# Attention scores of both head groups through one PSUM tile, the second group computed later in the turn

## The chip, the cores and the metric

The kernel runs on one core of a Trainium2 chip. A core has five engines with a queue each, which work side by side and meet through semaphores: TensorE (PE, matrix products; its weight loads are shown apart as PEld), VectorE (DVE), ScalarE (ACT), GpSimd (POOL) and SyncE (SP, which here issues most of the transfers). Products land in PSUM, in banks of 512 float32 per partition; everything else is worked on in SBUF, 128 partitions wide. The metric is the device time of one execution in microseconds (us).

## The reference

One encoder layer over 1024 frames of width 1024, in float32: an RMS norm, one large projection, two branches (sliding-window attention and a Mamba-2 scan), a gated merge and an output projection.

```python
def window_attention(q, k, v, q_gain, k_gain, sinks):
    ...
    scores = jnp.einsum('bclkgd,bcmkd->bckglm', q, k_band).astype(jnp.float32) * (HEAD_DIM ** -0.5)
    ...
    scores = jnp.where(valid, scores, -jnp.inf)
    sink = sinks.astype(jnp.float32).reshape(1, 1, ATTN_KV_HEADS, Q_PER_KV, 1, 1)
    m = jnp.maximum(jnp.max(scores, axis=-1, keepdims=True), sink)
    p = jnp.exp(scores - m)
    probs = p / (jnp.sum(p, axis=-1, keepdims=True) + jnp.exp(sink - m))
    o = jnp.einsum('bckglm,bcmkd->bclkgd', probs.astype(v.dtype), v_band)
    return o.reshape(b, s, ATTN_WIDTH)

def ssd_mixer(xbc, dt_raw, conv_w, conv_b, dt_bias, a_log, d_skip):
    ...
    a_cs = jnp.cumsum(dt * a, axis=2)
    seg = a_cs[:, :, :, None] - a_cs[:, :, None, :]
    decay = jnp.exp(jnp.where(causal, seg, -jnp.inf))
    ...
```

There are 16 attention heads of 64 (4 key heads with 4 query heads each), 32 scan heads in 4 groups, chunks of 64 frames, and a window of 128.

## The kernel before, in words

The program has three blocks. Block 1 normalises x, splits it into a high and a low part (X0) and computes the projections: q, k, v, the scan's inputs and gates go to DRAM. Block 3 does the two output projections, the merge and the last projection. The change is in block 2, a loop of 8 turns (`Fori(0, NT)` with index j), each for 128 frames of time.

In a turn PE does two kinds of work. The first is eight `half_unit` calls: each is 24 products of 128x512 (`matmuls`, L152) of a weight unit that has nothing to do with the attention; they are the rest of the projection z and g, and they are laid between the small steps as filler. The second is the turn's own small steps: `x_rows` (transposes of the scan's input), `scores`, `probs_T` (transposes of the probabilities), `b_rows_and_cb`, `attend`, `diag`, `off` and `new_state`. The other engines work on what these leave: DVE takes row maxima (`maxima`), normalises (`normalise`) and multiplies; ACT takes exponentials (`exps`, `decay`), copies results out of PSUM (`take_half`, `probs_out`) and prepares weights (`high`); POOL makes the low part of the weights (`low`) and `x_dd`. The order on each engine is the order in which the code calls these functions; an instruction that waits holds everything behind it on its engine.

PSUM has two tensors of four banks, F and M. In block 2, `F2` (F's banks 2 and 3) takes the filler, `O` is F's banks 0 and 1, `S` is M's banks 0 and 1, `Tb` is M's banks 2 and 3. `scores(0)` computes heads 0 to 7 into S, `scores(2)` heads 8 to 15 into O, one right behind the other. `maxima(r)` adds a mask and takes the maxima of four heads, a chain of four operations of which each waits for the one before; `exps(r)` is four exponentials of 128x128, each with a row sum. O is written again by `attend`, S by `b_rows_and_cb`, which waits until all four `exps` have ended.

The transfers of a turn are issued by SP in its own order. `csb`, 2 MB broadcast from `cs_d` (L680), is issued late in the turn before, and `causal(g)` on DVE works on it; `sc_done` counts 2 for each `scores`, `probs_ready` 1 for each `exps`, `norm_ready` 1 for each half of `normalise`. Before the loop PE waits for `pair_free[0]` and `pair_free[1]`, by which ACT says that it has taken the last results of block 1 out of F's banks 0, 1 and 2, 3.

Of the kernel before, what the change touches and what calls it, by code (L numbers as in the profile page):

```python
# [17 lines left out]
P = 128  # L18
# [57 lines left out]
def build(nc, a, out):  # L76
    f32, f32r = mybir.dt.float32, mybir.dt.float32r
    ALU, ACT, AX = mybir.AluOpType, mybir.ActivationFunctionType, mybir.AxisListType
# [18 lines left out]
    with root:  # L97
# [3 lines left out]
        def sems(*names):  # L101
            return [root.enter_context(nc.semaphore(n)) for n in names]
# [399 lines left out]
        def _(pe):  # L502
# [142 lines left out]
        (sc_done, xr_done, pt_done, pv_done, brt_done, cb_done, yd_done, yg_done, st_done) = sems(  # L645
            "sc_done", "xr_done", "pt_done", "pv_done", "brt_done", "cb_done", "yd_done", "yg_done", "st_done")
        (step2, negm_ready, sinkm_ready, norm_ready, xdt_ready, cbm_ready, wT_ready, y_taken,
         state_ready, yout_ready, ncs_ready, seg_ready) = sems(
            "step2", "negm_ready", "sinkm_ready", "norm_ready", "xdt_ready", "cbm_ready", "wT_ready",
            "y_taken", "state_ready", "yout_ready", "ncs_ready", "seg_ready")  # L650
        (probs_ready, sinke_ready, pT_ready, brow_ready, oT_ready, dec_ready, half_taken) = sems(
            "probs_ready", "sinke_ready", "pT_ready", "brow_ready", "oT_ready", "dec_ready", "half_taken")
        (xd_ready, xdd_ready, sdec_ready) = sems("xd_ready", "xdd_ready", "sdec_ready")
# [39 lines left out]

        @block.tensor
        def _(pe):
            pe.wait_ge(pair_free[0], 23)
            pe.wait_ge(pair_free[1], 22)
            with nc.tensor.Fori(0, NT) as j:
                def at(n, k):
# [2 lines left out]

                def scores(r0):

                    to = (S, O)[r0 // 2]
                    for c in range(4):
                        for u in range(2):
                            for half in range(2):
                                last = nc.tensor.matmul(to[64 * half:64 * half + 64, u, c * P:(c + 1) * P],  # L709
                                                        qs[64 * u:64 * u + 64, 2 * r0 + c, 64 * half:64 * half + 64],  # L710
                                                        ks[64 * u:64 * u + 64, r0 // 2, 64 * half:64 * half + P], start=True, stop=True)
                    last.then_inc(sc_done, 2)
# [48 lines left out]
                def half_unit(h):  # L761
                    n = h // 2
                    if h % 2 == 0:
                        pe.wait_ge(w_hi, at(4, B2 + n + 1))
                        pe.wait_ge(w_lo, at(4, B2 + n + 1))
                    pe.wait_ge(half_taken, at(8, h + 1))
                    matmuls(F2[:, h % 2, :], (B2 + n) % 2, X0, h % 2).then_inc(unit_done, 1)
# [6 lines left out]
                x_rows(0)  # L774
                x_rows(1)
                scores(0)
                scores(2)
                half_unit(0)
                half_unit(1)
                pe.wait_ge(norm_ready, at(4, 2))  # L780
                pe.wait_ge(xdt_ready, at(4, 2))
# [41 lines left out]
        def _(dve):  # L823
# [4 lines left out]
            for j in ch.loop(nc.vector.Fori, NT, 4 * 3 + 2 * 2):  # L828
                def at(n, k):
                    return j * n + k  # L830
# [4 lines left out]

                def maxima(r):

                    bank = (S, O)[r // 2][:, r % 2, :].rearrange("p (c m) -> p c m", c=4)

                    ch.link(nc.vector.tensor_scalar(bank[0:CH, :, 0:CH], bank[0:CH, :, 0:CH],  # L840
                                                    C("pad_mask")[0:CH, ds(j, 1)], None, ALU.add))
                    h4 = slice(4 * r, 4 * r + 4)
                    ch.link(nc.vector.tensor_reduce(stat[:, 0, h4], bank, AX.X, ALU.max))
                    ch.link(nc.vector.scalar_tensor_tensor(stat[:, 1, h4], stat[:, 0, h4], -1.0,
                                                           rq_sb[:, ds(j, 1), h4].rearrange("p a h -> p (a h)"), ALU.mult, ALU.mult))
                    nc.vector.tensor_tensor(negm[:, h4], stat[:, 1, h4], stat[:, 5, h4], ALU.min).then_inc(negm_ready, 1)

                def sink_shift(b):
                    h8 = slice(8 * b, 8 * b + 8)
                    dve.wait_ge(negm_ready, at(4, 2 * b + 2))  # L850
                    nc.vector.tensor_tensor(stat[:, 3, h8], C("sinks")[:, h8], negm[:, h8], ALU.add).then_inc(sinkm_ready, 1)
# [46 lines left out]
                maxima(0)  # L898
                maxima(1)
                sink_shift(0)  # L900
                dve.wait_ge(sc_done, at(4, 5))
                maxima(2)
                maxima(3)
                sink_shift(1)
                x_dt(0)
                x_dt(1)
                normalise(0)
                dve.wait_ge(cs_in, at(16, 16))
                causal(0)
                causal(1)  # L910
                normalise(1)
                dve.wait_ge(cb_done, at(1, 1))
                nc.vector.tensor_tensor(cbm[:], S[:, 1, :].rearrange("p (g l) -> p g l", g=GROUPS),
# [34 lines left out]
        def _(act):  # L948
            act.sem_inc(half_taken, 2)
            act.wait_ge(ncs_ready, 1)  # L950
            with nc.scalar.Fori(0, NT) as j:
                def at(n, k):
                    return j * n + k

                def exps(r):
                    act.wait_ge(negm_ready, at(4, r + 1))
                    for c in range(4):
                        h = 4 * r + c
                        last = nc.scalar.activation(probs[:, r, c, :], (S, O)[r // 2][:, r % 2, c * P:(c + 1) * P], ACT.Exp,
                                                    bias=negm[:, h:h + 1], scale=rq_sb[:, ds(j, 1), h:h + 1].rearrange("p a h -> p (a h)"),  # L960
                                                    accum_out=stat[:, 2, h:h + 1])
                    last.then_inc(probs_ready, 1)
# [496 lines left out]
```

## Time and profile before

| what | value |
|---|---|
| time, median of 3 runs | 1455.8 us (1455.62 to 1456.41) |
| the profiled execution | 1455.8 us, its span 1454.0 us |
| PE busy | 1419.9 us, 98% of the span |
| DVE, ACT, POOL busy | 718.9, 547.7, 466.9 us |
| block 2 (turns 1 to 8) | from about 547 us to about 1074 us of the span |
| one turn from the second on | 65.2 us |

In the rows further down, the columns of a timeline are the start in us from the span's start, the duration in us, engine, line, operation, what is written and read, shapes and count, and in brackets how long the engine sat idle before it and what released it. "PE M L709" is line 709 on PE writing M; tiles carved out of larger buffers go by the buffer's name (`sb_early` holds q, k, probabilities and more, `sb_acc` holds `csb`, `ecsb` and `yo`). The last column before "DMA share" in a table of windows, PEclk, is TensorE's granted clock: 1.00 is 2.4 GHz, 0.50 is 1.2 GHz.

### The profile page before, as it was taken

What the parts mean: (1) busy time and instruction counts of PE and PEld (TensorE: products, weight loads), DVE (VectorE), ACT (ScalarE), POOL (GpSimd) and SP (SyncE); (2) the same over time, 40 slices, a digit from 0 to 9 for tenths busy, and PEclk for the clock granted to TensorE, in tenths of its full rate; (3) what the DMA queues carried; (4) which work ended last, traced back from release to release, by engine and by line L of the source; (5) the groups of instructions that cost most, each with busy time, mean ns of one, the idle gap of its engine ahead of it and who ended that gap; (6) DMA issues with size and microseconds to landing.
All of it is one profiled execution on the core that took longest, in us unless ns stands there. A gap on an engine that the chain in (4) does not pass through costs nothing.

```text
span 1454.0 us, 21140 instructions
## 1 busy us (share of the span) xinstructions
PE 1419.9 (98%) x7336; PEld 1133.0 (78%) x7336; DVE 718.9 (49%) x794; ACT 547.7 (38%) x1004; POOL 466.9 (32%) x235
## 2 busy tenths in 40 slices
PE   5999999999999998999999999999999999999999
PEld 4877778888888887787887878787868888777787
DVE  6379964444444004464554546465566544455411
ACT  6342223223333125253634435253536633432200
POOL 2122221221121213233424332233327666433311
PEclk9999999999999999999999999999999999999999
DMA  5112232222222245778686666776585455434331
GB/s 231 58 51 101 102 113 89 87 100 88 101 87 101 101 153 129 199 155 203 169 231 152 189 199 156 198 163 204 151 295 201 159 179 198 159 116 173 131 110 63
DMA packets 164668, 212.48 MB, mean 146 GB/s; under 512 B 6320, under 2 KB 127408, under 8 KB 164640
## 3 DMA queue, kind: packets, MB, share of 16 engines
q1 hardware_dynamic: 127888, 163.60, 38.2%
q10 hardware_dynamic: 36656, 48.37, 9.2%
q8 instruction: 18, 0.29, 0.1%
q0 software_dynamic: 96, 0.13, 0.0%
q14 instruction: 10, 0.08, 0.0%
HBM read 150.87 MB, written 61.21 MB: 146 GB/s over the span
## 4 chain that ended last, share of the span: by engine, by line
PE 91%; issue 4%; DMA 2%; POOL 1%; DVE 1%; ACT 1%; ACTq 0%; POOLq 0%; DVEq 0%
PE F L152 71%; PE M L1394 3%; PE F L1394 3%; PE M L716 2%; PE M L759 2%; PE F L753 1%; PE F L746 1%; PE F L730 1%; DMA z_d<-sb_res 1%; PE M L753 1%; PE M L746 1%; POOL sb_res L1218 1%; PE F L1347 1%; PE M L740 1%; DMA sb_early<-gain 1%
## 5 line engine op out<-in xcount | busy, mean ns | idle before, releaser
L152 PE MATMUL F<-sb_X,sb_whl 128*128 128x512 f32 x4776 | 1136.1, 397 | 5.6 <-POOL sb_whl L162 2.9
L152 PEld LDWEIGHTS F<-sb_X,sb_whl 128*128 128x128 f32 x4776 | 892.1, 188 | 234.1 <-issue 20.7
L162 POOL TENSOR_TENSOR sb_whl<-sb_wst,sb_whl 128x1024 fp32r<-128x1024 f32 x109 | 272.9, 2504 | 799.5 <-ACT sb_whl L159 798.9
L159 ACT ACTIVATE sb_whl<-sb_wst 128x1024 fp32r<-128x1024 f32 x109 | 115.4, 1059 | 247.0 <-DMA sb_wst<-w_units 100.9
L985 ACT ACTIVATE sb_res<-F 128x512 f32<-128x512 f32 x64 | 38.4, 599 | 200.0 <-PE F L152 195.0
L491 DVE SCALAR_TENSOR_TENSOR sb_early<-F,sb_acc,sb_early 128x1023 f32<-128x1023 f32 (+2 forms) x72 | 92.3, 1282 | 10.5 <-DVE sb_early L489 0.2
L489 DVE TENSOR_SCALAR sb_early<-F,sb_acc 128x1024 f32<-128x1024 f32 x24 | 30.8, 1284 | 131.8 <-PE F L152 131.8
L976 ACT ACTIVATE sb_early<-sb_acc,sb_ncs_sb 128x128 f32<-128x128 f32 x256 | 77.5, 395 | 1.0 <-PE M L746 1.0
L456 DVE TENSOR_TENSOR sb_early<-sb_early 32x1024 f32<-32x1024 f32 x40 | 65.5, 1638 | 18.4 <-ACT sb_early L352 17.7
L880 DVE TENSOR_TENSOR sb_early<-sb_early 128x1024 f32<-128x1024 f32 x32 | 40.9, 1299 | 63.8 <-ACT sb_early L976 63.8
L1282 DVE SCALAR_TENSOR_TENSOR sb_X<-sb_X,sb_cst x16 | 54.6, 3412 | 35.8 <-POOL sb_part L1205 35.8
L840 DVE TENSOR_SCALAR M<-M,sb_cst 64x256 f32<-64x256 f32 x16 | 7.7, 481 | 112.7 <-PE M L709 112.7
L885 DVE TENSOR_TENSOR sb_acc<-sb_acc,M 128x512 f32<-128x512 f32 x16 | 11.0, 688 | 103.4 <-PE M L753 103.4
L379 ACT ACTIVATE sb_res<-sb_early,sb_acc 128x1024 f32<-128x1024 f32 x24 | 27.6, 1152 | 58.5 <-DVE sb_early L491 58.3
L1394 PE MATMUL M<-sb_whl,sb_X 128*128 128x512 f32 x192 | 47.7, 406 | 1.8 <-issue 1.8
L1041 POOL TENSOR_TENSOR sb_early<-sb_early,sb_ssd_sb 128x512 f32<-128x512 f32 x32 | 32.8, 1046 | 51.6 <-DVE sb_early L855 51.6
L1279 DVE TENSOR_TENSOR sb_X<-sb_X x16 | 23.6, 1474 | 50.8 <-ACT sb_X L1229 50.8
L1394 PE MATMUL F<-sb_whl,sb_X 128*128 128x512 f32 x192 | 46.1, 396 | 0.0
L1394 PEld LDWEIGHTS M<-sb_whl,sb_X 128*128 128x128 f32 x192 | 37.2, 194 | 11.2 <-issue 2.2
L1205 POOL TENSOR_TENSOR sb_part<-sb_X 128x1024 f32 x16 | 30.3, 1895 | 47.6 <-DVE sb_X L1279 47.6
L1048 POOL TENSOR_TENSOR sb_part<-sb_part,sb_ssd_sb 128x512 f32<-128x512 f32 x32 | 32.8, 1046 | 36.9 <-PE F L753 36.9
L1394 PEld LDWEIGHTS F<-sb_whl,sb_X 128*128 128x128 f32 x192 | 36.1, 188 | 8.7
(166 smaller groups left out, 1250.9 us busy)
## 6 DMA issues: line engine op xcount, KB each, us to landing
sb_wst<-w_units SPq DMA_DIRECT2D x109, 512.0 KB, 3.6
sb_acc<-cs_d SPq DMA_DIRECT2D x8, 2048.0 KB, 20.7
x_d<-sb_res ACTq DMA_DIRECT2D x24, 512.0 KB, 2.6
z_d<-sb_res ACTq DMA_DIRECT2D x24, 512.0 KB, 2.6
sb_early<-x_d SPq DMA_DIRECT2D x8, 1024.0 KB, 7.8
sb_acc<-ecs_d SPq DMA_DIRECT2D x16, 512.0 KB, 23.6
g_d<-sb_res ACTq DMA_DIRECT2D x16, 512.0 KB, 6.2
y_d<-sb_acc ACTq DMA_DIRECT2D x8, 1024.0 KB, 15.1
```

The costliest lines, as they stand in the source:

```text
L152: last = nc.tensor.matmul(bank, whl[:, slot, wp, k, :], act[:, ap, k, half * HALF:(half + 1) * HALF], start=(k == 0 and wp == 0 and ap == ...
L159: return nc.scalar.activation(whl[:, slot, 0], wst[:, slot], ACT.Copy)
L162: return nc.gpsimd.tensor_tensor(whl[:, slot, 1], wst[:, slot], whl[:, slot, 0].bitcast(f32), ALU.subtract)
L456: sw = nc.vector.tensor_tensor(cv[dst:dst + 32, p, :], gq[src:src + 32, p, :], sin[src:src + 32, :], ALU.mult)
L491: ins = nc.vector.scalar_tensor_tensor(acc[:, back:], raw[:, 0:T - back], tap(3 - back), acc[:, back:], ALU.mult, ALU.add)
L880: nc.vector.tensor_tensor(dec[:, g % 2], dec[:, g % 2], cbm[:, g, :].unsqueeze(1).to_broadcast([P, HG, P]), ALU.mult).then_inc(wT_ready, 1)
L976: last = nc.scalar.activation(dec[:, g % 2, h, :], csb[:, HG * g + h, :], ACT.Exp, bias=ncs_sb[:, ds(j, 1), HG * g + h:HG * g + h + 1].rea ...
L985: nc.scalar.activation(res[:, p, (h % 2) * HALF:(h % 2 + 1) * HALF], F2[:, h % 2, :], ACT.Copy).then_inc(half_taken, 1)
L1041: nc.gpsimd.tensor_tensor(xdd[:, g, :].rearrange("p (h d) -> p h d", d=HD), xdt[:, g, :].rearrange("p (h d) -> p h d", d=HD), per_head(de_ ...
L1048: nc.gpsimd.tensor_tensor(to, to, per_head(cd_sb, HG * g, HG), ALU.mult).then_inc(sdec_ready, 1)
L1282: nc.vector.scalar_tensor_tensor(split_tile(X, 1, i, s), y, C("ssd_gain", q0, q0 + 8)[:, ds(i * 2 + s, 1)], tile(X, 0, i, s), ALU.mult, AL ...
L1394: last = nc.tensor.matmul(row_bank(t), X0[:, ap, k, t * P:(t + 1) * P], w_half[:, wp, (k % 2) * HALF:(k % 2 + 1) * HALF], start=(k == 0 an ...
```

## The change

All four head groups' scores now go through S. `scores(2)` can't be computed until `exps(0)` and `exps(1)` have read S, so PE waits for the second count of `probs_ready` of the turn and computes `scores(2)` between `half_unit(0)` and `half_unit(1)`. On DVE, `x_dt(0)`, `x_dt(1)`, the wait for `csb` and `causal(0)`, `causal(1)` are called ahead of `maxima(2)`. O isn't used before `attend`, and the wait for `pair_free[0]` ahead of the loop is gone. `sc_begun` is counted up and nobody waits for it.

```diff
         @block.tensor
-            pe.wait_ge(pair_free[0], 23)
             pe.wait_ge(pair_free[1], 22)
...
                 def scores(r0):
-                    to = (S, O)[r0 // 2]
...
-                                last = nc.tensor.matmul(to[64 * half:64 * half + 64, u, c * P:(c + 1) * P],
+                                last = nc.tensor.matmul(S[64 * half:64 * half + 64, u, c * P:(c + 1) * P],
...
                 scores(0)
+                half_unit(0)
+                pe.wait_ge(probs_ready, at(4, 2))
+                pe.sem_inc(sc_begun, 1)
                 scores(2)
-                half_unit(0)
                 half_unit(1)
                 pe.wait_ge(norm_ready, at(4, 2))
...
                 def maxima(r):
-                    bank = (S, O)[r // 2][:, r % 2, :].rearrange("p (c m) -> p c m", c=4)
+                    bank = S[:, r % 2, :].rearrange("p (c m) -> p c m", c=4)
...
                 sink_shift(0)
+                x_dt(0)
+                x_dt(1)
+                dve.wait_ge(cs_in, at(16, 16))
+                causal(0)
+                causal(1)
                 dve.wait_ge(sc_done, at(4, 5))
                 maxima(2)
                 maxima(3)
                 sink_shift(1)
-                x_dt(0)
-                x_dt(1)
                 normalise(0)
-                dve.wait_ge(cs_in, at(16, 16))
-                causal(0)
-                causal(1)
                 normalise(1)
...
-                        last = nc.scalar.activation(probs[:, r, c, :], (S, O)[r // 2][:, r % 2, c * P:(c + 1) * P], ACT.Exp,
+                        last = nc.scalar.activation(probs[:, r, c, :], S[:, r % 2, c * P:(c + 1) * P], ACT.Exp,
```

On PE, at the start of a turn, stood this before (L709 is `scores`, L152 a `half_unit`, L716 behind them the first transposes of `probs_T`; M and F are the PSUM tensors):

```order
L709 MATMUL M<-sb_early 64x128 x16
L709 MATMUL F<-sb_early 64x128 x16
L764 REGISTER_ALU
L766 ISA [waits w_lo,w_hi]
L152 MATMUL F<-sb_X,sb_whl 128x512 [waits half_taken]
L152 MATMUL F<-sb_X,sb_whl 128x512 x23
L766 REGISTER_ALU
L152 MATMUL F<-sb_X,sb_whl 128x512 [waits half_taken]
L152 MATMUL F<-sb_X,sb_whl 128x512 x23
L780 REGISTER_ALU
L716 MATMUL M<-sb_cst,sb_early 128x128 [waits xdt_ready,norm_ready]
```

In the changed kernel (lines are shifted by one to three) PE has at the same place:

```order
L708 MATMUL M<-sb_early 64x128 x16
L763 REGISTER_ALU
L765 ISA [waits w_lo,w_hi]
L152 MATMUL F<-sb_X,sb_whl 128x512 [waits half_taken]
L152 MATMUL F<-sb_X,sb_whl 128x512 x23
L777 REGISTER_ALU
L708 MATMUL M<-sb_early 64x128 [waits probs_ready]
L708 MATMUL M<-sb_early 64x128 x15
L765 REGISTER_ALU
L152 MATMUL F<-sb_X,sb_whl 128x512 [waits half_taken]
L152 MATMUL F<-sb_X,sb_whl 128x512 x23
L715 MATMUL M<-sb_cst,sb_early 128x128 [waits xdt_ready,norm_ready]
```

The second 16 products of the scores moved behind the first half unit, into M, and got a wait of their own.

On DVE, behind the maxima of the first two head groups (L851 is `sink_shift(0)`), stood the next maxima, of F:

```order
L851 TENSOR_TENSOR sb_early<-sb_cst,sb_early 128x8 [waits negm_ready]
L901 REGISTER_ALU
L840 TENSOR_SCALAR F<-F,sb_cst 64x4x64 [waits sc_done]
L61 REGISTER_ALU
L843 TENSOR_REDUCE sb_early<-F 128x4 [waits step2]
```

Now DVE has there (L856 is `x_dt`, L872 `causal`, L841 the first operation of `maxima(2)`):

```order
L852 TENSOR_TENSOR sb_early<-sb_cst,sb_early 128x8 [waits negm_ready]
L856 ISA [waits xr_done]
L856 TENSOR_TENSOR sb_early<-M,sb_ssd_sb 128x512
L856 ISA [waits xr_done]
L856 TENSOR_TENSOR sb_early<-M,sb_ssd_sb 128x512
L904 REGISTER_ALU
L872 ISA [waits cs_in]
L872 TENSOR_TENSOR sb_acc<-sb_acc,sb_ssd_sb 128x1024
L872 ISA
L872 TENSOR_TENSOR sb_acc<-sb_acc,sb_ssd_sb 128x1024
L907 REGISTER_ALU
L841 TENSOR_SCALAR M<-M,sb_cst 64x4x64 [waits sc_done]
```

Two `x_dt`, a wait for a transfer and two `causal` moved ahead of the second pair of maxima.

## Rows read from the trace of the kernel before

**Rows 1.** Windows of PE, turn 2: window, length, busy, PEclk, DMA share, GB/s

```profile
618.38:683.58 65.20, 65.20 (x437) 1.00 0.78 183
```

**Rows 2.** Timeline of PE at the start of turn 2

```profile
618.38 1.10 PE L709 MATMUL M<-sb_early 64*64 64x128 f32 x32
619.30 1.05 PE L709 MATMUL F<-sb_early 64*64 64x128 f32 x32
620.28 11.47 PE L152 MATMUL F<-sb_X,sb_whl 128*128 128x512 f32 x48
631.59 1.47 PE L716 MATMUL M<-sb_cst,sb_early 128*128 128x128 f32 x12
```

**Rows 3.** Timeline of ACT in turn 2: first exponentials

```profile
621.94 1.28 ACT L959 ACT_TABLE_LOAD   x1 [2.78 <-DVE sb_early L846]
...
626.30 0.48 ACT L959 ACTIVATE sb_early<-M,sb_early,sb_rq_sb 128x128 f32<-128x128 f32 x1
626.64 0.22 ACT L959 ACTIVATION_READ_ACCUMULATOR sb_early<-M,sb_early,sb_rq_sb 128x1 f32 x1
```

**Rows 4.** Timeline of DVE and POOL in turn 2

```profile
619.66 0.48 DVE L840 TENSOR_SCALAR M<-M,sb_cst 64x256 f32<-64x256 f32 x1 [4.48 <-PE M L709]
...
623.57 0.48 DVE L840 TENSOR_SCALAR F<-F,sb_cst 64x256 f32<-64x256 f32 x1
...
627.04 1.29 DVE L855 TENSOR_TENSOR sb_early<-M,sb_ssd_sb 128x512 f32<-128x512 f32 x2
...
627.93 2.05 POOL L1041 TENSOR_TENSOR sb_early<-sb_early,sb_ssd_sb 128x512 f32<-128x512 f32 x2 [6.32 <-DVE sb_early L855]
...
629.27 1.86 DVE L866 TENSOR_TENSOR sb_early<-sb_early 128x512 f32<-128x512 f32 x2
...
631.05 2.35 DVE L871 TENSOR_TENSOR sb_acc<-sb_acc,sb_ssd_sb 128x1024 f32<-128x1024 f32 x2
...
633.32 0.15 DVE L862 TENSOR_TENSOR sb_early<-sb_early 128x8 f32<-128x8 f32 x1
...
633.75 1.29 DVE L866 TENSOR_TENSOR sb_early<-sb_early 128x512 f32<-128x512 f32 x2
```

**Rows 5.** The tile cs_d, its issues for turns 2 and 3 and their time to landing

```profile
L680 SPq DMA_DIRECT2D sb_acc<-cs_d x1: 408/408/408, 605.5 to 605.5; - x1
...
DMA to landing us min/median/max: 20.8/20.8/20.8
...
L680 SPq DMA_DIRECT2D sb_acc<-cs_d x1: 402/402/402, 671.0 to 671.0; - x1
...
DMA to landing us min/median/max: 21.1/21.1/21.1
```

**Rows 6.** Timeline of turn 1

```profile
547.50 1.06 PE L716 MATMUL M<-sb_cst,sb_early 128*128 128x128 f32 x8 [1.68 <-ACTq L395]
...
561.59 0.60 ACT L985 ACTIVATE sb_res<-F 128x512 f32<-128x512 f32 x1 [4.95 <-DMA z_d<-sb_res]
...
562.18 2.36 DVE L871 TENSOR_TENSOR sb_acc<-sb_acc,sb_ssd_sb 128x1024 f32<-128x1024 f32 x2 [1.37 <-DMA sb_acc<-cs_d]
...
565.47 0.23 ACT L959 ACTIVATION_READ_ACCUMULATOR sb_early<-F,sb_early,sb_rq_sb 128x1 f32 x1
...
565.76 1.11 PE L716 MATMUL M<-sb_cst,sb_early 128*128 128x128 f32 x4 [3.02 <-ACT sb_early L959]
```

**Rows 7.** Windows: window, length, PE, PEld, DVE, ACT, POOL busy, PEclk, DMA, GB/s

```profile
545.00:549.00 4.00, 2.32 (x32) 1.71 (x33) 0.00 (x0) 1.97 (x2) 1.10 (x1) 1.00 0.39 119
565.40:568.80 3.40, 3.04 (x13) 2.95 (x14) 1.85 (x5) 3.40 (x9) 0.03 (x1) 0.50 0.39 40
1360.70:1364.10 3.40, 3.40 (x10) 2.66 (x9) 1.39 (x2) 0.53 (x1) 1.27 (x1) 0.50 0.45 154
```

**Rows 8.** Timeline and chain of the end, in order of time

```profile
1359.36 7.40 PE L1394 MATMUL M<-sb_whl,sb_X 128*128 128x512 f32 x24 [1.78 <-issue]
...
1366.76 5.60 PE F L1394 x24
```

More of the change, by code:

```diff
@@ L647, in build @@
         (step2, negm_ready, sinkm_ready, norm_ready, xdt_ready, cbm_ready, wT_ready, y_taken,
-         state_ready, yout_ready, ncs_ready, seg_ready) = sems(
+         state_ready, yout_ready, ncs_ready, sc_begun, seg_ready) = sems(
             "step2", "negm_ready", "sinkm_ready", "norm_ready", "xdt_ready", "cbm_ready", "wT_ready",
-            "y_taken", "state_ready", "yout_ready", "ncs_ready", "seg_ready")
+            "y_taken", "state_ready", "yout_ready", "ncs_ready", "sc_begun", "seg_ready")
         (probs_ready, sinke_ready, pT_ready, brow_ready, oT_ready, dec_ready, half_taken) = sems(
```

## The prediction

> **What bounds the kernel now.** I read the table of windows first: from scores to scores, turn 2 takes 65.20 us, PE is busy for all 65.20 of it, and the granted clock is 1.00 [rows 1]. So from turn 2 on nothing but PE's own work sets the time; no wait of DVE, ACT or POOL costs anything, and an edit that takes no instruction from PE can't make these turns shorter. It can only make them longer, by a wait of PE that wasn't there. The timeline of PE shows where the cover lies: 16 + 16 products of scores, then two half units as one stretch of 48 products, then at 631.59 the first transpose of `probs_T` [rows 2]. Only turn 1 has idle time on PE: 1.68 us ahead of the first transpose, released by ACT (the wait for `pair_free[0]`), and 3.02 us ahead of `b_rows_and_cb`, until ACT's last exponential [rows 6]. These are all that the edit can win.
>
> **The change, part by part.** Every sum below is made against the profiled execution, 1455.8 us with a span of 1454.0 us, which is also the median of the three runs.
>
> PE does the same 160 kinds of step in the same number; scores into M take as long as scores into F: 619.30 to 620.28, 0.98 us [rows 2]. No matmul is saved. The added `sem_inc` I cost at nothing, an instruction of the queue.
>
> *The first new wait.* In turn 2 scores(0) starts at 618.38, and half unit 0 would now start where scores(2) stood, at 619.30. Two half units last from 620.28 to 631.59, so one takes 5.65 us [rows 2], and it ends at 624.95. PE then needs the end of `exps(1)`. That chain is not changed by the edit: maxima start at 619.66 [rows 4], ACT reloads its table for 1.28 us at 621.94, and the last of the eight exponentials reads its sum until 626.64 + 0.22 = 626.86 [rows 3]. From such an end to PE's start there lie 0.06 us (565.47 + 0.23 = 565.70 to 565.76) [rows 6]. So PE waits from 624.95 to 626.92, 1.97 us. The order shows the table load's place unchanged, since ACT's sequence of calls is.
>
> *The second new wait.* scores(2) runs from 626.92 to 627.90, half unit 1 until 633.55. That is 1.96 us behind the 631.59 of before. But `probs_T` also waits for `normalise(0)` on DVE, and DVE now has more ahead of it. `x_dt(0)` starts where the third maxima stood, 623.57 [rows 4]. POOL's `x_dd`, released by it, ends 2.94 us after it (627.04 to 627.93 + 2.05 = 629.98) [rows 4], so at 626.51. While POOL works, DVE operations between SBUF tiles stretch: the pair of L866 took 1.86 us beside it and 1.29 us without [rows 4], so I let `causal` begin with POOL's end. `csb` lands at 605.5 + 20.8 = 626.3 [rows 5], a little sooner. `causal(0)` and `causal(1)` take 2.35 us [rows 4] and end at 628.86; the scores would have let DVE start at 626.92 + 1.28 = 628.20 (1.28 from 618.38 to 619.66 [rows 2, 4]), so the two `causal` decide. Two maxima and the sink shift take 3.47 us (623.57 to 627.04), `normalise(0)` 1.72 us (633.32 to 633.75 + 1.29) [rows 4], the release 0.06: PE goes on at 634.11. That is 0.56 us of a second wait, and 2.52 us later than before. In turn 3 `csb` lands at 671.0 + 21.1 = 692.1, 8.5 us after the start at 683.58 [rows 1, 5], against 8.1 for POOL's end: 0.4 us more, 2.9. It is the latest of the seven turns. Six turns of 2.52 and one of 2.9 are 18.0 us.
>
> What stands behind the waiting instruction on PE is the whole rest of the turn. It moves as a block: ACT's `probs_out`, the turn's weights, `decay` and DVE's second half are released by PE or wait less, since POOL's and the queue's work goes on meanwhile. `b_rows_and_cb` needs `exps(3)`: ACT begins 2.28 us behind the maxima (619.66 to 621.94), needs no table load here, and takes 3.64 us for eight exponentials (623.22 to 626.86) [rows 3, 4]: 628.86 + 2.28 + 3.64 = 634.78, while the step itself now stands at 634.11 + 1.03 = 635.14. So no third wait, by little. SP issues the same transfers, released by the later half of the turn, so `csb` comes no sooner relative to the next turn. Bounds for the sum of a turn: 1.97 (only the first wait; the maxima don't wait for the transfer) and 3.5 (`csb` another us late).
>
> *Turn 1.* Without `pair_free[0]` PE can begin up to 1.68 us earlier [rows 6]. But `csb` lands only at 562.18, as the row of L871 shows, and DVE waits for it ahead of the third maxima now: causal until 564.54, maxima 3.47, normalise 1.72, release 0.06: `probs_T` at 569.79. ACT, held by the store until 561.59 [rows 6], isn't later than that. `probs_T` then takes 1.03 us (eight transposes, 1.06 [rows 6]), so `b_rows_and_cb` starts at 570.82 instead of 565.76: 5.1 us late, whatever the early start brought. The clock fell before behind the 3.02 us (0.50 from 565.40 to 568.80 [rows 7]) and will behind the longer wait, so I add 0.6 for a somewhat longer spell (0 to 1.8). Turn 1 costs 5.7 us, between 3.4 (all of 1.68 kept) and 6.9.
>
> *The clock.* Behind an idle stretch of 1.78 us at 1357.6 the granted clock was 0.50 from 1360.70 to 1364.10 [rows 7, 8], that is 1.2 GHz where 1.00 is 2.4 GHz, and 24 products took 7.40 us where the next 24 took 5.60: 1.80 us [rows 8]. Behind the 1.68 us at 545.8 it stayed at 1.00 [rows 6, 7]. The new wait of 1.97 us lies just beyond both, so I expect a fall in about four of the seven turns. A fall stretches half unit 1 by 1.8 us; 0.56 of it lies under the second wait, 1.24 is left: 5.0 us for four, 0 for none, 8.7 for all seven.
>
> The Trainium skill ("TensorE: Matmul & The Clock Gate", section "HAM oscillation — how this bites in real kernels") ties the fall to idle gaps longer than any that I expect in turns 2 to 8. By that rule the clock would cost nothing there and the time would be 1479.5. The trace disagrees: its 1.78 us were followed by a fall.
>
> **Sum.** 1455.8 + 18.0 + 5.7 + 5.0 = 1484.5 us.
>
> **The rivals.**
> - *The clock stays at 2.4 GHz in turns 2 to 8.* For it: 1.68 us were too short, and the new one is an estimate. Against: 1.78 was enough. 1479.5 us.
> - *It falls in every turn.* For it: every stretch over 1.7 us that the rows show was followed by 0.50. Against: 1.68 and 1.78 lie so close that length alone can't be the rule. 1455.8 + 18.0 + 5.7 + 8.7 = 1488.2 us.
> - *Only the first wait counts.* The maxima don't wait for `causal`, because POOL and DVE disturb each other less, and the early start of turn 1 is kept: 7 x 1.97 + 3.4 = 17.2, 1473 us. Against: 2.35 us of `causal` behind a landing at 626.3 alone end at 628.65.
> - *The turn of 65.2 us gets longer by more than I see*: `csb` later by 1 us in each turn, since the stores meet it (7 x 1.0 on top of the sum): 1491.5 us.
> - *Turn 1's gain outweighs.* Not slower: the early start takes away the 1.68 us, and with it the 3.02 us and the clock behind it (1.4 us) go, some 6.1 us won, and the waits of the later turns are covered. It decides at 6.1 / 7 = 0.87 us of new wait a turn; below that the kernel is faster, at best 1449.7 us. For it: `x_rows` and scores(0) don't touch F's banks 0 and 1. Against: `csb` at 562.18 and the 1.97 us, of which 1.1 would have to go; ACT's table load alone is 1.28, but DVE's chain would still hold `probs_T`.
> - *The change doesn't do what it says*: if PE's wait were met early, nothing would change. `probs_ready` is counted once for each `exps`, four a turn, so the second count of a turn can't come before `exps(1)`.
>
> **How the numbers follow.** Forecast (falls in some turns, 1481 to 1487): 0.45. Clock stays: 0.17. Falls in all: 0.13. Only the first wait: 0.13. Longer than I see: 0.09. Not slower: 0.03. The range from 1473 to 1490 leaves out the last two and half of the third-last's lower end. A difference of 0.2% or 2.9 us is about what a measurement can tell: all cases but the last are slower by more, 0.97; the last I split into 0.01 faster and 0.02 the same.
>
> **What would show it.** In the changed profile: a new row on PE, scores(2), idle some 1.9 us, released by ACT's exponentials, seven or eight times; idle time of 0.3 to 0.9 us ahead of `probs_T`, released by DVE's `normalise`; DVE's row of `causal` with idle time released by the transfer from `cs_d`; turns of 67.7 us where the clock stays and about 69 where it falls; in turn 1 `probs_T` near 569.8 us of the span, behind an idle stretch of 7 to 8 us. I am wrong if scores(2) starts without a wait, if the turns stay under 66.5 us, or if the idle time ahead of `probs_T` is the larger of the two.

## The result: 1480.0 us, slower by 1.6%

| what | before, same chip | changed |
|---|---|---|
| median of 4 runs | 1455.93 us | 1480.03 us (1477.63 to 1480.75) |
| ratio, 95% interval | | 1.0164 (1.0151 to 1.0176) |
| profiled execution, span | 1455.8, 1454.0 | 1480.75, 1478.9 us |
| PE busy | 1419.9 | 1426.7 us |
| scores(0) of turns 1, 2, 3, 8 begin at | 548.49, 618.38, 683.58, 1009.61 | 546.93, 626.02, 693.97, 1032.63 us |

The time of the profiled execution is 24.95 us longer. The table of windows says where it comes from. For PE in turns 2, 3 and 5 of the changed kernel (window, length, busy, PEclk, DMA share, GB/s; the row for turn 2 before is [rows 1]):

```profile
626.02:693.97 67.95, 65.86 (x437) 1.00 0.69 177
693.97:761.61 67.64, 65.89 (x437) 1.00 0.69 177
829.24:897.30 68.06, 65.89 (x438) 1.00 0.70 177
```

A turn that took 65.20 us and had no idle time on PE takes 67.77 us in the mean, (1032.63 - 626.02) / 6, and PE idles for about 2 us of it. The granted clock is 1.00 throughout. The pace of the products in block 1 is that of before (859 of them from 200 to 400 us of the span in both profiles), so the difference doesn't come from there. What PE waits for stands in the list of its waits (waiter, releaser: us in all, times, longest):

```profile
PE M L708 <- ACT sb_early L960: 14.4, 8, 2.2
PE M L715 <- DVE sb_early L867: 7.8, 4, 6.9
```

Eight waits for ACT's exponentials ahead of scores(2) (L708), and 7.8 us ahead of the transposes of the probabilities (L715) for DVE's `normalise` (L867), of which 6.9 are in turn 1. Neither was there before. The timeline of PE at the start of turn 2, beside [rows 2]:

```profile
626.02 1.10 PE L708 MATMUL M<-sb_early 64*64 64x128 f32 x32
627.05 5.86 PE L152 MATMUL F<-sb_X,sb_whl 128*128 128x512 f32 x24
634.67 1.10 PE L708 MATMUL M<-sb_early 64*64 64x128 f32 x32 [1.75 <-ACT sb_early L960]
635.70 5.86 PE L152 MATMUL F<-sb_X,sb_whl 128*128 128x512 f32 x24
641.89 1.53 PE L715 MATMUL M<-sb_cst,sb_early 128*128 128x128 f32 x12 [0.33 <-DVE sb_early L867]
```

and of POOL and DVE, in the same turn, beside [rows 4]:

```profile
632.14 2.04 POOL L1042 TENSOR_TENSOR sb_early<-sb_early,sb_ssd_sb 128x512 f32<-128x512 f32 x2 [2.87 <-DVE sb_early L856]
...
634.37 2.36 DVE L872 TENSOR_TENSOR sb_acc<-sb_acc,sb_ssd_sb 128x1024 f32<-128x1024 f32 x2 [1.82 <-DMA sb_acc<-cs_d]
636.64 0.48 DVE L841 TENSOR_SCALAR M<-M,sb_cst 64x256 f32<-64x256 f32 x1
...
640.54 1.29 DVE L867 TENSOR_TENSOR sb_early<-sb_early 128x512 f32<-128x512 f32 x2
```

The turn reads as one chain: PE finishes half unit 0 and stands still for 1.75 us; DVE stands still for 1.82 us until the transfer from `cs_d` lands, does the two `causal`, and only then the third maxima, which wait for nothing of their own any more; `normalise(0)` ends at 641.83 and PE follows at 641.89, 15.87 us into the turn. In turn 3 the list of idle time shows no second wait (65.89 busy, 1.75 idle), yet `normalise(0)` ends at 709.46 and the transposes begin at 709.51. The ends of products are modelled, so a wait of some tenths behind the last product is drawn as busy time. To size this wait, compare turn lengths of kernels, not the idle column.

Turn 1 (timeline of PE and of DVE's first `causal`; before [rows 6]):

```profile
556.01 1.75 PE L708 MATMUL M<-sb_early 64*64 64x128 f32 x32 [2.16 <-ACT sb_early L960]
557.68 6.76 PE L152 MATMUL F<-sb_X,sb_whl 128*128 128x512 f32 x24
...
563.82 1.23 DVE L872 TENSOR_TENSOR sb_acc<-sb_acc,sb_ssd_sb 128x1024 f32<-128x1024 f32 x1 [9.93 <-DMA sb_acc<-cs_d]
...
571.35 2.82 PE L715 MATMUL M<-sb_cst,sb_early 128*128 128x128 f32 x12 [6.90 <-DVE sb_early L867]
```

DVE stands still for 9.93 us until `csb` lands, and everything behind it with it, the maxima that PE's transposes need included. So PE idles for 6.90 us. The clock is at 1.2 GHz for most of the first stretch here, which begins with scores(2) behind its 2.16 us, and in the second, from within the idle stretch on (windows of PE):

```profile
556.00:559.50 3.50, 3.49 (x36) 0.54 0.50 139
568.00:576.00 8.00, 4.65 (x21) 0.50 0.66 40
```

Sum of the profiled execution: turn 1 ends 7.64 us late (626.02 against 618.38), turns 2 to 8 add 17.9, and 0.6 us are given back behind the loop.

### The profile page after: what moved, and what is told of

Read it like the earlier page. It is cut to its first block, busy times and chain, and to the rows that moved or that the text cites. A ratio compares the mean times of both kernels' runs of the same rounds, so it can differ in the third digit from the quotient of the medians.

```text
span 1478.9 us, 21147 instructions
## 1 busy us (share of the span) xinstructions
PE 1426.7 (96%) x7336; PEld 1133.8 (77%) x7336; DVE 713.5 (48%) x794; ACT 549.3 (37%) x1004; POOL 462.9 (31%) x235
## 4 chain that ended last, share of the span: by engine, by line
PE 43%; issue 34%; DMA 10%; POOL 5%; DVE 4%; ACT 2%; SPq 1%; ACTq 0%; POOLq 0%; DVEq 0%
PE F L152 28%; DMA sb_acc<-cs_d 7%; POOL sb_whl L162 5%; PE M L1395 3%; PE F L1395 3%; DMA sb_wst<-w_units 3%; PE M L715 2%; PE M L758 1%; PE F L729 1%; PE F L752 1%; DVE sb_X L1319 1%; PE F L745 1%; PE F L1348 1%; PE M L752 1%; PE M L745 1%
## 5 line engine op out<-in xcount | busy, mean ns | idle before, releaser
L152 PE MATMUL F<-sb_X,sb_whl 128*128 128x512 f32 x4776 | 1139.5, 398 | 4.3 <-POOL sb_whl L162 2.7
L152 PEld LDWEIGHTS F<-sb_X,sb_whl 128*128 128x128 f32 x4776 | 892.7, 188 | 233.6 <-issue 20.4
L881 DVE TENSOR_TENSOR sb_early<-sb_early 128x1024 f32<-128x1024 f32 x32 | 44.6, 1413 | 67.5 <-ACT sb_early L977 67.5
L841 DVE TENSOR_SCALAR M<-M,sb_cst 64x256 f32<-64x256 f32 x32 | 15.3, 479 | 110.9 <-PE M L708 110.9
L960 ACT ACTIVATE sb_early<-M,sb_early,sb_rq_sb 128x128 f32<-128x128 f32 x128 | 56.6, 462 | 26.7 <-DVE sb_early L847 26.6
L872 DVE TENSOR_TENSOR sb_acc<-sb_acc,sb_ssd_sb 128x1024 f32<-128x1024 f32 x32 | 37.9, 1225 | 21.2 <-DMA sb_acc<-cs_d 21.2
L715 PE MATMUL M<-sb_cst,sb_early 128*128 128x128 f32 x288 | 39.3, 283 | 7.9 <-DVE sb_early L867 7.8
## 6 DMA issues: line engine op xcount, KB each, us to landing
sb_acc<-cs_d SPq DMA_DIRECT2D x8, 2048.0 KB, 20.9
```

The lines of the kernel that those rows point to most:

```text
L152: last = nc.tensor.matmul(bank, whl[:, slot, wp, k, :], act[:, ap, k, half * HALF:(half + 1) * HALF], start=(k == 0 and wp == 0 and ap == ...
L715: last = nc.tensor.transpose(bank[:, c * P:(c + 1) * P], src(c), C("ident"))
L881: nc.vector.tensor_tensor(dec[:, g % 2], dec[:, g % 2], cbm[:, g, :].unsqueeze(1).to_broadcast([P, HG, P]), ALU.mult).then_inc(wT_ready, 1)
L960: last = nc.scalar.activation(probs[:, r, c, :], S[:, r % 2, c * P:(c + 1) * P], ACT.Exp, bias=negm[:, h:h + 1], scale=rq_sb[:, ds(j, 1), ...
```

## The experiments

All kernels of a comparison ran on one chip beside the kernel before. Its median was 1454.04 us in the first group (e1 to e4), 1454.6 in the second (e5 to e8), 1459.1 in the third (p1 to p3) and 1454.0 in the last (p6); the changed kernel itself had 1455.93 beside it. So across groups the ratios are compared, not the medians.

| kernel | median us | ratio to before (95%) | a turn, us |
|---|---|---|---|
| changed | 1480.03 | 1.0164 (1.0151 to 1.0176) | 67.77 |
| e1, `causal` back behind `normalise(0)` | 1470.88 | 1.0123 (1.0106 to 1.0140) | 67.38 |
| e2, PE's start as before | 1480.79 | 1.0179 (1.0162 to 1.0196) | 67.67 |
| e3, two tiles, no wait for exponentials | 1478.09 | 1.0163 (1.0146 to 1.0180) | 67.68 |
| e4, e1 and e3 together | 1456.75 | 1.0017 (1.0008 to 1.0027) | 65.56 |
| e5, one tile, scores(2) behind two half units | 1453.85 | 0.9996 (0.9983 to 1.0009) | 65.55 |
| e8, longer first wait, 480 bytes | 1459.84 | 1.0030 (1.0017 to 1.0042) | 68.38 |
| e6, `take_half(0)` later, from before | 1454.81 | 0.9997 (0.9986 to 1.0008) | 65.60 |
| e7, e6 and a later wait for F's banks | 1453.60 | 0.9989 (0.9980 to 0.9999) | 65.21 |
| p1, before and 480 bytes | 1437.36 | 0.9863 (0.9837 to 0.9889) | 65.60 |
| p2, before and 32 bytes | 1444.40 | 0.9921 (0.9891 to 0.9950) | 65.59 |
| p3, changed and 480 bytes | 1455.29 | 0.9980 (0.9959 to 1.0001) | 68.20 |
| p6, e5 and 480 bytes | 1427.68 | 0.9822 (0.9804 to 0.9840) | 64.61 |

The last column is the mean of turns 2 to 7 of the profiled execution; for e1 and e2 it is the mean of those of them in which the clock did not fall. In e8 and p3 it fell in all six. Before, it is 65.21 us.

### e1: the order on DVE alone is undone

```diff
 x_dt(1)
-dve.wait_ge(cs_in, at(16, 16))
-causal(0)
-causal(1)
 dve.wait_ge(sc_done, at(4, 5))
...
 normalise(0)
+dve.wait_ge(cs_in, at(16, 16))
+causal(0)
+causal(1)
```

> The changed kernel, with the wait for csb and causal(0), causal(1) on DVE moved back behind normalise(0). Theory: PE's turn is the longer of two chains that run side by side, the wait for exps(1) followed by scores(2) and half unit 1 (probs_T at +15.5 us of the turn), and causal behind the landing of csb followed by maxima, normalise (at +15.9). Then only the first is left: turns 2 to 8 take 67.5 to 67.6 us, the idle time ahead of probs_T is gone, and turn 1 no longer waits for csb, some 5 us won there: about 1474 us. Rival A (csb costs nothing, the second wait is only the lengthened normalise): 1480 as the changed kernel. Rival B (what DVE has to do ahead of the maxima is the whole loss): about 1460.

Measured: 1470.88 us. PE in turns 2 and 3 (windows), its start of turn 2, the half unit behind the wait of turn 3, and the one wait of turn 1 for the exponentials ahead of `b_rows_and_cb` (timeline):

```profile
617.93:685.31 67.38, 65.62 (x438) 1.00 0.70 181
685.31:754.25 68.94, 67.20 (x438) 0.98 0.67 174
...
626.58 1.10 PE L708 MATMUL M<-sb_early 64*64 64x128 f32 x32 [1.76 <-ACT sb_early L960]
633.31 1.47 PE L715 MATMUL M<-sb_cst,sb_early 128*128 128x128 f32 x12
...
694.98 7.41 PE L152 MATMUL F<-sb_X,sb_whl 128*128 128x512 f32 x24
...
566.71 0.66 PE L715 MATMUL M<-sb_cst,sb_early 128*128 128x128 f32 x4 [1.90 <-ACT sb_early L960]
```

The second wait is gone, in turn 1 with its 6.90 us; the first stays. In turns 2 to 8 that is only 0.39 us each (67.77 to 67.38); most of the gain is turn 1's: from 546.38 to 617.93 it takes 71.55 us, in the changed kernel 79.09. One fall of the clock, in turn 3, takes back 68.94 - 67.38 = 1.56 us. So the two profiles put `causal` ahead of the maxima at 7.54 + 7 x 0.39 = 10.3 us; by the ratios of the two comparisons (1.0164 and 1.0123) the kernels differ by some 6 us. Either way most of it is paid once.

### e2: PE's early start alone is undone

```diff
+pe.wait_ge(pair_free[0], 23)
 pe.wait_ge(pair_free[1], 22)
```

> The changed kernel, with the wait for pair_free[0] ahead of the loop put back. Theory: turn 1 hangs on the landing of csb at about 562 to 564 us, so a start 1.5 us sooner or later changes nothing: within 1 us of the changed kernel, 1480. The first scores start at 548.5, probs_T of turn 1 still near 570 to 571. Rival (the early start is kept to the end): 1481.5 to 1482.

Measured: 1480.79 us, as the changed kernel. PE's first transposes of the loop and those of the probabilities in turn 1, turns 4 and 6, and the half unit behind the wait of turn 8:

```profile
546.99 1.06 PE L716 MATMUL M<-sb_cst,sb_early 128*128 128x128 f32 x8 [1.68 <-ACTq L395]
...
569.92 2.83 PE L716 MATMUL M<-sb_cst,sb_early 128*128 128x128 f32 x12 [6.84 <-DVE sb_early L868]
...
759.86:828.78 68.92, 67.16 (x437) 0.98 0.70 175
...
896.27:965.19 68.92, 67.17 (x437) 0.98 0.69 175
...
1042.77 7.40 PE L152 MATMUL F<-sb_X,sb_whl 128*128 128x512 f32 x24
```

The 1.68 us are back, and nobody notices: scores(2) of turn 1 waits for the exponentials until 556.18, in the changed kernel until 556.01, and the wait for DVE comes behind it. The early start was worth nothing that can be told. And in three of the turns 2 to 8 (4, 6 and 8) the clock fell, for 68.92 - 67.67 = 1.25 us in turns 4 and 6, behind the same wait, 1.73 to 1.76 us, that left it alone in the changed kernel.

### e3: the wait for the exponentials alone is taken away

The orders on PE and DVE stay as changed; scores(2) goes into O again, so that it has nothing to wait for (`maxima` and `exps` read it there; their lines are left out).

```diff
+pe.wait_ge(pair_free[0], 23)
...
-last = nc.tensor.matmul(S[64 * half:64 * half + 64, u, c * P:(c + 1) * P],
+last = nc.tensor.matmul((S, O)[r0 // 2][64 * half:64 * half + 64, u, c * P:(c + 1) * P],
...
 half_unit(0)
-pe.wait_ge(probs_ready, at(4, 2))
-pe.sem_inc(sc_begun, 1)
 scores(2)
```

> The changed kernel with two tiles again: scores(2) goes into O, PE doesn't wait for probs_ready, and pair_free[0] is waited for; PE's order (scores(2) behind half unit 0) and DVE's order (causal ahead of maxima(2)) stay. Theory of two chains side by side: the DVE chain alone still puts probs_T at +15.9 us, so the turns still take 67.8 us, now with one idle stretch of 2.5 us ahead of probs_T: about 1479. Rival (the two waits add up, and the one for the single tile is 1.75 us of the 2.6): turns of 66 us, about 1466.

Measured: 1478.09 us. PE from the start of turn 2, and its wait in the list:

```profile
624.48:692.10 67.62, 65.79 (x438) 1.00 0.75 179
...
631.31 1.10 PE L709 MATMUL F<-sb_early 64*64 64x128 f32 x32
...
640.02 1.53 PE L716 MATMUL M<-sb_cst,sb_early 128*128 128x128 f32 x12 [1.83 <-DVE sb_early L866]
...
PE M L716 <- DVE sb_early L866: 21.1, 8, 8.0
```

The first wait is gone and the second took nearly all of it: 1.83 us ahead of the transposes, 21.1 us in all. DVE's chain over the transfer sets their time whether or not PE waited before. The turns take 67.68 us in the mean, 0.09 less than in the changed kernel.

### e4: both together

The two diffs above, of e1 and of e3, in one kernel.

> Both: two tiles and no wait for probs_ready, and causal back behind normalise(0). What is left of the change is that scores(2) stands behind half unit 0 on PE, and x_dt ahead of maxima(2) on DVE. Theory: with both chains cut the turns take 65.2 to 65.3 us and the time is that of the kernel before, 1456 to 1457. Rival (the place of scores(2) costs in itself, since maxima(2) start late): normalise ends after half unit 1, turns of 66 us, 1462.

Measured: 1456.75 us. PE in turn 3, and its start of turn 2:

```profile
685.19:750.77 65.58, 65.58 (x437) 1.00 0.68 181
...
619.65 1.10 PE L709 MATMUL M<-sb_early 64*64 64x128 f32 x32
...
626.47 1.10 PE L709 MATMUL F<-sb_early 64*64 64x128 f32 x32
...
633.20 1.47 PE L716 MATMUL M<-sb_cst,sb_early 128*128 128x128 f32 x12
```

PE is always busy again. The two waits lie side by side: alone, one brings 0.09 us a turn (e3) and the other 0.39 (e1), together 67.77 - 65.56 = 2.21. What is left of the edit on PE is the position of scores(2) (on DVE `x_dt` still stands ahead of `maxima(2)`, but PE waits for nothing): from scores(0) to the transposes 633.20 - 619.65 = 13.55 us, before 631.59 - 618.38 = 13.21 [rows 2]. Splitting the scores around a half unit costs 0.34 us a turn without any wait. PE then goes from the filler's 128x512 products to 64-row products and back twice instead of once; that this switching is the reason is argued, not shown by itself. In the changed kernel most of it lies under the first wait.

### e5: one tile for all scores, without the waits

Can the free PSUM tile be had for nothing? scores(2) goes behind half unit 1, `b_rows_and_cb` behind half unit 2. DVE does `normalise(0)` ahead of `maxima(2)`, then `causal`; ACT does `probs_out(0)` and `probs_out(1)` ahead of `exps(2)`. The diff against the changed kernel shows PE's part.

```diff
 half_unit(0)
+half_unit(1)
 pe.wait_ge(probs_ready, at(4, 2))
 pe.sem_inc(sc_begun, 1)
 scores(2)
-half_unit(1)
...
 probs_T(1)
-b_rows_and_cb()
 half_unit(2)
+b_rows_and_cb()
```

> One tile S for all scores, as in the changed kernel, but with a place where the wait is covered: scores(2) stands behind half units 0 and 1, and b_rows_and_cb behind half unit 2; DVE normalises the first eight heads ahead of maxima(2), causal comes behind the maxima; ACT copies the first transposed probabilities out ahead of exps(2). Theory (the tile costs nothing, the uncovered wait does): exps(1) ends 8.5 us into the turn and scores(2) is reached at 12.5, so no wait in turns 2 to 8; only the switching of PE between half units and scores is left, 0.3 us a turn as the run without waits showed, and turn 1 starts 1.6 us sooner: 1454 to 1458 us. Rival (one tile leaves PE's later steps without what they need, b_rows_and_cb waits for exps(3)): 2 us or more a turn, 1470.

Measured: 1453.85 us, no difference from before that can be told. PE in turn 2:

```profile
613.95:679.50 65.55, 65.55 (x437) 1.00 0.69 185
...
613.95 1.10 PE L708 MATMUL M<-sb_early 64*64 64x128 f32 x32
...
626.39 1.10 PE L708 MATMUL M<-sb_early 64*64 64x128 f32 x32
```

Turns take 65.55 us with PE always busy; in turn 1 PE waits 1.1 us for a `take_half`, and in the whole list no wait is for an exponential. So one tile costs no wait once the exponentials lie behind two half units (11.5 us) and not one (5.65 us, estimate of [rows 2]). It isn't quite free: a turn is 0.34 us longer than before, as in e4, 2.4 us in seven turns, and turn 1 pays for that, as it begins at 546.93 and takes 67.02 us where it began at 548.49 and took 69.89. The moves of `b_rows_and_cb`, `normalise(0)`, `causal` and `probs_out` were not tried one by one, so it is this whole order that does it.

### e6 and e7: the wait of turn 1 in the kernel before

The 3.02 us of [rows 6] come from ACT, which stands in `take_half(0)` for a store. e6 moves that call behind `exps(3)`; e7 also moves the wait for `pair_free[0]` between scores(0) and scores(2).

```diff
 sink_exp(0)
-take_half(0)
 exps(2)
 exps(3)
 sink_exp(1)
+take_half(0)
 take_half(1)
...
-pe.wait_ge(pair_free[0], 23)
...
 scores(0)
+pe.wait_ge(pair_free[0], 23)
 scores(2)
```

The edits of `pair_free[0]` are in e7 alone.

> The kernel before, with ACT's take_half(0) moved behind exps(2), exps(3) and sink_exp(1). In turn 1 take_half(0) waits until 561.6 for a store, and exps(2) and exps(3) behind it, so that PE sits idle 3.0 to 3.5 us ahead of b_rows_and_cb and then runs at 0.50 for a while. Theory: with take_half(0) behind them exps(3) ends near 560 and this wait and the clock's fall go: 3 + 1.4 us won, 1450 to 1452 where the kernel before has 1455; the other turns stay at 65.2. Rival (the store, or take_half(0) itself, is what PE needs next, for half unit 2): the idle time only moves ahead of half unit 2, and at most 1 us is won.

> As the run before it, and besides, the wait for pair_free[0] stands between scores(0) and scores(2), since only scores(2) writes F's bank 0. PE can start turn 1 about 1.6 us sooner and waits some 0.2 us at scores(2): 1.4 us more won, about 1449 to 1450. Rival (turn 1 hangs on ACT's exponentials or on a transfer, and the early start is lost, as in the changed kernel): the same time as without it.

Measured: 1454.81 and 1453.60 us, where a gain was expected for both (1450 to 1452, and 1449 to 1450). e7's 0.1% is at the edge of what can be told. Waits of `b_rows_and_cb` in e6, turns 1 and 2, and the half unit behind the second:

```profile
564.96 0.65 PE L716 MATMUL M<-sb_cst,sb_early 128*128 128x128 f32 x4 [1.77 <-DMA sb_early<-x_d]
...
633.83 0.65 PE L716 MATMUL M<-sb_cst,sb_early 128*128 128x128 f32 x4 [2.12 <-DMA sb_early<-x_d]
...
635.13 5.85 PE L152 MATMUL F<-sb_X,sb_whl 128*128 128x512 f32 x24
```

The same step now waits for its own input from DRAM, and turn 2 has got a wait that it did not have. The ACT wait was only the later of two. In e7 the wait for this input in turn 1 is 3.97 us: the early start is spent there. Behind e6's 2.12 us the clock stayed at 1.00.

### e8: a longer first wait

The changed kernel, with two copies of 128x20 on ACT between `exps(0)` and `exps(1)`, so that PE's first wait gets longer; they need a tensor of 480 bytes a partition, which lies between the small constants and the large tensors. A `memset` of it ahead of the loop is left out of the diff.

```diff
+gap_sb = sbuf("gap", [P, 120])
...
 exps(0)
+for n in range(2):
+    nc.scalar.activation(gap_sb[:, 20 * n + 20:20 * n + 40], gap_sb[:, 0:20], ACT.Copy)
 exps(1)
```

> The changed kernel with two small copies of 128x20 on ACT between exps(0) and exps(1), which only make exps(1) end later, by 0.4 to 0.5 us. Theory of the clock: in turns 2 to 8 PE's idle stretch of 1.75 us is just at the edge, with none to two falls in a run; at 2.2 us most turns have a stretch at 0.50, and each such turn is 1.2 to 1.6 us longer. Two chains give 0.2 us a turn on top. Together 1486 to 1490 us. Rival (the clock doesn't fall for such stretches): 1481.5 us, all turns within 0.3 us of each other at 67.9.

Measured: 1459.84 us, 20 us *faster* than the changed kernel (ratios 1.0030 and 1.0164), against both expectations. PE in turn 2, the spell behind its wait, a stretch of block 1, and the wait in turns 2 and 8:

```profile
610.73:679.10 68.37, 66.28 (x438) 0.98 0.71 176
620.50:623.80 3.30, 3.30 (x16) 0.52 1.15 347
200.00:400.00 200.00, 200.00 (x884) 1.00 0.27 99
...
619.58 1.10 PE L709 MATMUL M<-sb_early 64*64 64x128 f32 x32 [2.09 <-ACT sb_early L962]
620.62 7.31 PE L153 MATMUL F<-sb_X,sb_whl 128*128 128x512 f32 x24
...
1029.86 1.72 PE L709 MATMUL M<-sb_early 64*64 64x128 f32 x32 [2.08 <-ACT sb_early L962]
```

On the question asked the kernel does as expected: behind 2.09 us the clock fell in all seven turns 2 to 8, and a turn takes 68.38 us. The spell doesn't begin at the same point of each: scores(2) takes 1.10 us in turn 2 and 1.72 in turn 8, behind the same wait. But block 1, which the edit does not touch, is faster: 884 products from 200 to 400 us, where both kernels without the tensor have 859. The only thing that differs there is where tensors lie in SBUF.

### p1, p2, p3: the place in SBUF alone

A tensor that nobody uses, behind `eps`, in the kernel before (p1 480 bytes a partition, p2 32) and in the changed one (p3, 480).

```diff
 eps = sbuf("eps", [P, 1])
+sbuf("gap", [P, 120])
```

> The kernel before with the same unused 480 bytes behind eps. Theory: the same products get faster there too, 34 us less: about 1421 us. Rival (the faster pace belongs to the changed order): 1455.

> The kernel before with an unused tensor of 32 bytes instead of 480. 480 moves X0 by 15 times 32 bytes. Theory A (what counts is whether X0 starts at an odd or an even multiple of 32 bytes): as with 480 bytes, 1421 us. Theory B (what counts is a coarser distance, such as X0's from the weights whl, which 480 bytes make a multiple of 2048): 1455, no change.

> The changed kernel with an unused tensor of 480 bytes a partition behind eps, as the run with the two small copies had it; nothing else. That run was 20 us faster than the changed kernel instead of slower, and its products of 128x512 came every 226 ns instead of 233 (884 against 859 in 200 us). Theory: the place of X0, X1 and the rest in SBUF alone makes that, 5160 such products by 6.6 ns, 34 us: 1446 us, with turns of about 66.8 us and PE's idle stretch still 1.7 to 1.8 us; against this one the two copies cost 14 us, 1.8 a turn, the clock's fall in each. Rival (the copies on ACT change the pace of the products): 1480 as without the tensor.

PE from 200 to 400 us of the span, always busy at clock 1.00, in the order before, p2, p1:

```profile
200.00:400.00 200.00, 200.00 (x859) 1.00 0.25 94
```

```profile
200.00:400.00 200.00, 200.00 (x876) 1.00 0.27 97
```

```profile
200.00:400.00 200.00, 200.00 (x884) 1.00 0.27 100
```

A product comes every 232.8 ns before (200 us / 859), every 228.3 with 32 bytes, every 226.2 with 480. The times follow: ratios 0.9921 and 0.9863. p3 against the changed kernel is 0.9980 / 1.0164 = 0.982, e8 0.987 (p1 against before: 0.986), so the tensor accounts for e8. That an unused tensor moves the pace is shown; why is not. The two expectations for 32 bytes were either the whole gain or none, and both fell: it is more than half. p3's turn 2 and its wait:

```profile
610.40:678.60 68.20, 66.33 (x437) 0.97 0.66 178
...
619.04 1.10 PE L709 MATMUL M<-sb_early 64*64 64x128 f32 x32 [1.87 <-ACT sb_early L961]
```

Faster filler is less cover: half unit 0 ends sooner, the exponentials don't, and the wait grows from 1.75 to 1.87 us. The clock fell in six of the turns 2 to 8 (not in turn 8). That is one reason why p3 missed its 1446 us. p1 missed 1421 because its turns now have waits ahead of `b_rows_and_cb` for a transfer:

```profile
PE M L717 <- DMA sb_early<-x_d: 9.7, 6, 2.7
PE M L717 <- ACT sb_early L960: 4.3, 1, 4.3
```

In turns 2 to 7 PE is busy for some 0.75 us less each (64.46 in turn 6, 65.20 before), but they take 65.60 us in the mean, longer than the 65.21 of before: what p1 wins, it wins in blocks 1 and 3. In turn 6 the wait is 2.26 us and the granted clock is 1.00 for the whole turn.

### p6: e5 and 480 bytes

The diff of e5 and that of p1 in one kernel.

> The run with one tile and scores(2) behind two half units, with the unused 480 bytes besides. In the kernel before with the 480 bytes PE waited 9.7 us in six turns for bc, the transfer that b_rows_and_cb reads; here b_rows_and_cb stands behind half unit 2, 5.5 us later. Theory: 5160 products by 6.6 ns, 34 us, are won in full against this order without the tensor, since nothing waits for bc: 1420 us, turns of 64.2 to 64.4 us. Rival (the transfers bound the turn as such, whatever stands where): the turns stay at 65.5 to 66 us and the time at 1432 or more.

Measured: 1427.68 us, ratio 0.9822, the fastest kernel here. PE in turn 2:

```profile
599.23:663.78 64.55, 64.55 (x437) 1.00 0.66 187
```

With the quicker products e5's order pays: p1 loses up to 2.7 us in a turn to the transfer, p6, at 64.61 us a turn, has `b_rows_and_cb` half a unit later and no such wait. That is 0.9822 / 0.9863, 0.4% below p1 (from two chips' comparisons, so only roughly).

## Why the prediction was right, and in which terms it was not

Predicted 1484.5 us in a range of 1473 to 1490; measured 1480.0, slower as said. The measured time lies next to the rival "the clock stays in turns 2 to 8" (1479.5), and in the profiled execution this is what happened.

- *PE has no slack from turn 2 on, so a wait there is paid in full.* Right: e4, with both waits gone, is at 65.56 us a turn.
- *The first wait, 1.97 us.* Measured 1.75. The exponentials ended 8.50 us into the turn (predicted 8.48) and scores(2) began at 8.65 (8.54), so the chain on ACT and DVE was right to 0.1 us. The term was too large because half unit 0 ended later, 6.89 us into the turn and not 6.57: that splitting the scores costs PE time, 0.34 us a turn in e4, was missed, and here it lies under the wait.
- *The second wait, 0.56 us, by DVE behind POOL and the transfer.* The mechanism was right: `causal` began 8.35 us into turn 2 (8.13 predicted), and the transposes at 15.87 (15.73). But it was the transfer, landing at 613.2 + 21.1 = 634.3, that released `causal`; POOL ended at 634.18. In turn 3, where the transfer came earlier, `causal` began beside POOL, at 701.88 of the span, and took 2.46 us instead of 2.36. e1 prices what DVE's order adds at 0.39 us a turn. Turns 2 to 8 together: 18.0 predicted, 7 x 2.56 = 17.9 measured. That equality is partly luck: turn 3, predicted as the latest with 2.9 us, is 2.43 us longer than before, and turns 2 and 5, predicted at 2.52, are 2.75 and 2.86 us longer. And the split into 1.97 and 0.56 us isn't what each wait is worth: DVE's chain alone makes turns 2.5 us longer than before (e3), the first wait and the split scores alone 2.2 (e1).
- *Turn 1, 5.7 us.* Too small: 7.64. The mechanism was the one named (DVE stands for `csb`, the early start is lost, as e2 shows), but I took the landing from the row of before, 562.18, and it was 563.8: 1.6 us. The transfer was issued at 541.5 instead of 541.1 and took 22.2 us instead of 20.9. Much of that belongs to this one execution: in e2 and e3 `causal` begins at 562.39 and 562.34, and turn 2 at 624.59 and 624.48, 6.2 and 6.1 us late. The clock at 1.2 GHz lasted longer, some 1.0 us for 0.6 predicted: 7.64 - 5.1 - 1.6 = 0.9 to 1.0.
- *The clock in turns 2 to 8, 5.0 us.* This is the step that failed in the profiled execution: 0. The price of a single fall was about right, 1.24 predicted against 1.25 in e2 (and 1.56 in e1's turn 3), and that it hits some turns and not others was right in kind, but the count was not. Idle time ahead of scores(2) and falls in turns 2 to 8, over the profiles: changed 1.73 to 1.76 us, none; e1 1.74 to 1.76, one; e2 1.73 to 1.76, three; p3 1.87, six; e8 2.09, seven. The same length goes either way, four times of 21. That p3 and e8 fall more often goes with their longer waits, but they also have the quicker products, and elsewhere longer stretches left the clock at 1.00: 2.12 us in turn 2 of e6, 2.26 in turn 6 of p1, both ahead of `b_rows_and_cb`. So the length of an idle stretch doesn't decide alone, as the prediction had said of 1.68 and 1.78 us; what else decides stays open. How many falls the unprofiled executions of the changed kernel had isn't known; on record they took 1477.6 to 1482.8 us.

The Trainium skill ("TensorE: Matmul & The Clock Gate", section "HAM oscillation — how this bites in real kernels") ties falls to idle gaps longer than any in these turns. Turns 2 to 8 of the changed kernel's profile agree with it, and its turn 1 (0.54 behind 2.16 us), e1, e2, p3 and e8 do not: there the clock was at 1.2 GHz behind 1.73 to 2.09 us.

What the sum owed to the terms: 18.0 + 5.7 + 5.0 = 28.7 predicted, 17.9 + 7.64 + 0 - 0.6 (behind the loop) = 24.95 found.

## What to carry to other kernels

Two chains that end close together at a point hide each other: taking away one wait (e1, e3) shows 0.1 to 0.4 us a turn where both together hold 2.2, so undo both before calling either cheap. Before a step is made to wait for another engine, lay as much independent work ahead of it as the chain is long: behind two half units, and with the order of e5, the single tile costs nothing in sum; behind one, with `causal` where it was (e1), it costs 1.2%. And an operation that waits for a transfer belongs behind those that others are waiting for: moved ahead of the maxima, it cost 4.5 us (76.37 in e3, 71.88 in e4) to 7.5 us (79.09 against e1's 71.55) in the first turn alone, where the transfer had been issued only 5 to 7 us ahead of the turn.

## What the hardware showed that I had not expected

- *The pace of products depends on where tensors lie in SBUF.* 232.8, 228.3 and 226.2 ns a product with 0, 32 and 480 bytes in between, and 0.8 to 1.8% of the kernel's time, as much as the whole change. Any edit that adds or removes a tensor can be mistaken for its own effect. The cause stays open; no run here tells bank, alignment and neighbour apart.
- *The clock can fall behind idle stretches of 1.73 us, or not.* Behind the same wait of 1.73 to 1.76 us it fell in none, one and three of seven turns, behind 1.87 and 2.09 us in six and seven, and it stayed behind 2.12 us (e6) and 2.26 us (p1) elsewhere in a turn. No threshold of length fits these rows.
- *Putting a group of 64-row products between two half units costs 0.34 us a turn* with no wait shown (e4, and e5 as much). That the change of kind is the cause is argued.
